# The opening of an encoder trunk in six parts of 1, 1, 1, 1, 2 and 2 feature blocks in place of four parts of 2

**Profiler page.** How to read it: one execution, slowest core, us unless ns; L and a number is a source line. 1 busy time by engine, 2 the same in 40 slices (tenths; PEclk the granted TensorE clock), 3 DMA queues, 4 the chain that set the end, 5 groups by cost and what they waited for, 6 DMA issues and landing times.

```text
span 706.9 us, 9053 instructions
## 1 busy us (share of the span) xinstructions
PE 679.8 (96%) x3327; PEld 462.4 (65%) x3327; DVE 385.1 (54%) x785; ACT 152.1 (22%) x366; POOL 36.6 (5%) x35
## 2 busy tenths in 40 slices
PE   6999999999998999999989999999999999999997
PEld 4788788887746845534357878888876585554443
DVE  3765175756867755257361032867655367343934
ACT  3003322323002223111131112223220122321111
POOL 1000030020011000000000001100200000000000
PEclk8999999999999999999999999999999999999999
DMA  9999634686999789999999343367896926999996
GB/s 321 374 376 377 234 142 156 241 341 257 399 401 407 282 282 349 396 368 392 389 393 393 140 164 120 120 237 295 349 345 236 406 96 206 363 360 379 396 389 230
DMA packets 82039, 213.81 MB, mean 302 GB/s; under 512 B 7550, under 2 KB 16836, under 8 KB 76872
## 3 DMA queue, kind: packets, MB, share of 16 engines
q1 hardware_dynamic: 78864, 211.57, 79.8%
q10 hardware_dynamic: 3128, 1.63, 0.9%
HBM read 212.13 MB, written 1.05 MB: 302 GB/s over the span
## 4 chain that ended last, share of the span: by engine, by line
PE 84%; DMA 7%; DVE 3%; SPq 2%; ACT 2%; issue 1%; ACTq 1%; POOL 0%; DVEq 0%; POOLq 0%
PE psum L1890 27%; PE psum L2312 12%; PE psum L2161 7%; PE psum L2345 5%; PE psum L2174 4%; PE psum L1835 4%; PE psum L1968 4%; PE psum L2225 4%; DMA ring<-in_w_e_down 3%; DMA ring<-in_w_o 2%; PE psum L2369 2%; SPq L649 2%; PE psum L2266 2%; PE psum L2120 2%; PE psum L2014 2%; PE psum L1953 2%
## 5 line engine op out<-in xcount | busy, mean ns | idle before, releaser
L1890 PE MATMUL psum<-hT,ring 128*128 128x256 f32 x768 | 169.9, 379 | 0.0
L1890 PEld LDWEIGHTS psum<-hT,ring 128*128 128x128 f32 x768 | 145.7, 190 | 20.5 <-issue 0.8
L2312 PE MATMUL psum<-ring,work 128*32 128x512 f32 (+2 forms) x448 | 85.4, 594 | 3.2 <-DVE work L1625 1.9
L2312 PEld LDWEIGHTS psum<-ring,work 128*32 128x32 f32 (+2 forms) x448 | 29.5, 129 | 56.9 <-issue 53.8
L1890 PE MATMUL psum<-work,ring 128*128 128x256 f32 x256 | 56.2, 380 | 1.9 <-DVE work L1409 1.1
L2161 PE MATMUL psum<-ring,work 128*128 128x512 f32 (+1 forms) x160 | 56.3, 509 | 1.5 <-DMA ring<-in_w_o 1.5
L1890 PEld LDWEIGHTS psum<-work,ring 128*128 128x128 f32 x256 | 48.4, 190 | 10.1 <-DVE work L1409 2.0
L2345 PE MATMUL psum<-ring,work 128*32 128x512 f32 (+2 forms) x256 | 51.7, 598 | 0.8 <-DMA ring<-in_w_e_down 0.8
L1425 DVE SCALAR_TENSOR_TENSOR work<-ring,c_act,work 128x2048 f32<-128x2048 f32 x21 | 49.6, 2361 | 2.3 <-DMA ring<-in_w_ada 2.1
L1835 PE MATMUL psum<-ident,work 128*128 128x128 f32 (+3 forms) x266 | 40.3, 282 | 7.4 <-POOL minus_half L724 2.9
L2161 PEld LDWEIGHTS psum<-ring,work 128*128 128x128 f32 x160 | 29.9, 190 | 26.7 <-issue 22.8
(11 more groups left out here) (253 smaller groups left out, 783.8 us busy)
## 6 DMA issues: line engine op xcount, KB each, us to landing
ring<-in_w_ada SPq DMA_DIRECT2D x20, 2048.0 KB, 9.3
ring<-in_w_in SPq DMA_DIRECT2D x12, 2048.0 KB, 13.7
ring<-in_w_e_down SPq DMA_DIRECT2D x16, 1024.0 KB, 10.0
ring<-in_w_e_gate SPq DMA_DIRECT2D x64, 256.0 KB, 6.1
ring<-in_w_e_up SPq DMA_DIRECT2D x64, 256.0 KB, 6.5
ring<-in_w_e_gate SPq DMA_DIRECT2D x24, 512.0 KB, 7.7
ring<-in_w_e_up SPq DMA_DIRECT2D x24, 512.0 KB, 9.3
ring<-in_w_e_down SPq DMA_DIRECT2D x24, 512.0 KB, 11.0
```

The costliest lines, as they stand in the source:

```text
L1890: ins = nc.tensor.matmul(psum[:, b, m * S:(m + 1) * S], w[:, q, a + m * P:a + (m + 1) * P], src[:, q, :], start=q == 0, stop=q == k - 1)
L2312: ins = nc.tensor.matmul(psum[k * width:(k + 1) * width, 4 + i % 2, :] .rearrange("p (g n) -> p g n", g=2), gathered(q, i * P + k * width, ...
```

**Starting point.**

| what | value |
|---|---|
| time, median of 3 runs | 709.86 us (709.63 to 710.25) |
| the profiled execution: its time, its span | 708.66 us, 706.9 us |
| TensorE, VectorE, ScalarE busy | 96%, 54%, 22% of the span |
| DMA in the first four slices of 17.7 us | 321, 374, 376, 377 GB/s |
| chain of waits: turns of x from | 8.86 us |
| chain of waits: first products, 16 of them | 12.59 us to 15.24 us |
| chain of waits: first unit's products from | 18.11 us |
| chain of waits: last product of the opening ends | 61.20 us |

**Reference program.**

```python
mod = jax.nn.silu(c) @ w_ada[l] + b_ada[l]          # c: (1, 1024), w_ada[l]: (1024, 6144)
sh1, sc1, gt1, sh2, sc2, gt2 = jnp.split(mod[:, None, :], 6, axis=-1)
h = rmsnorm(x, g_mix[l]) * (1 + sc1) + sh1          # x: (1, 256, 1024)
x = x + gt1 * mixer(h, ...)                         # begins with proj = h @ w_in[l]
...                                                 # then a routed mixture of experts
```

**Change tried.** The opening's eight blocks are divided 1, 1, 1, 1, 2, 2. The transfers keep their order, with smaller chunks for the single blocks. In single blocks shift and scale are scaled in one pass 256 wide; in pairs in two such passes, as before. The products of part 0 come ahead of the turns of the parameters and of x, and `first_columns(0)` between the two token tiles. In parts after the first, the next part's columns come ahead of unit 2 and not of unit 3. The keep-busy turns before the opening are 24 and not 18, and four more stand ahead of part 0. The wait of the transfers for the parameters comes one chunk later.

```diff
+    FIRST_PARTS = ((0, 1), (1, 2), (2, 3), (3, 4), (4, 6), (6, 8))
+    PAIRS_FROM = 4
+    LAST_PART = len(FIRST_PARTS) - 1
+    SUMS = (0, 1, 2, 3, 5, 7)
...
-        for i in range(4):
-            a = i * 2 * P
-            shift, scale = (w_ada[0, :, k * D + a:k * D + a + 2 * P].rearrange("(c p) n -> p c n", p=P) for k in range(2))
-            chunk(("ada", 0, i), [(C, 0, 0, shift), (C, 0, 2 * P, scale, first_scale_loaded[i])],
-                  first_sums(0, 2 * i) if i else ada_products_done(0))
-            chunk(("first", i), [(2, 0, 0, w_in[0, a:a + 2 * P, o_cc:o_cc + FIRST_COLS]
+        for i, (a, b) in enumerate(FIRST_PARTS):
+            n = (b - a) * P
+            shift, scale = (w_ada[0, :, k * D + a * P:k * D + b * P].rearrange("(c p) n -> p c n", p=P) for k in range(2))
+            chunk(("ada", 0, i), [(C, 0, 0, shift), (C, 0, n, scale) + ((first_scale_loaded[i - PAIRS_FROM],)
+                                                                       if i >= PAIRS_FROM else ())],
+                  first_sums(0, SUMS[i]) if i else ada_products_done(0))
+            chunk(("first", i), [(2, 0, 0, w_in[0, a * P:b * P, o_cc:o_cc + FIRST_COLS]
...
-                if n == 0:
+                if n == 1:
                     sp.wait_ge(params_loaded.sem, 16 * 6)
...
+            act.wait_ge(*ada_products_done(0))
+            nc.scalar.activation(ada_row[:, 0:2 * P], psum[:, 6, 0:2 * P], ACT.Identity).then_inc(first_row.sem, 1)
             for b in range(1, 4):
                 act.wait_ge(*xnT_ready(0, 1 if b == 1 else 3))
                 nc.scalar.activation(hT[:, 2 * b, :], psum[:, 2 + b // 2, b % 2 * S:(b % 2 + 1) * S], ACT.Identity) \
                     .then_inc(first_raw.sem, 1)
-            act.wait_ge(*ada_products_done(0))
-            nc.scalar.activation(ada_row[:, :], psum[:, 6, :], ACT.Identity).then_inc(first_row.sem, 1)
-            first_block(0)
-            first_block(1)
+                if b == 1:
+                    first_block(0)
+            first_block(2)
...
                 w = slot(("ada", 0, i), C)
-                for k in range(2):
+                for k in range(2 if i >= PAIRS_FROM else 1):
                     at = slice(k * 2 * P, (k + 1) * 2 * P)
...
-            first_modulation(0)
-            first_block(0)
-            for i in range(1, 4):
+            for i in range(1, LAST_PART + 1):
                 scale_first(i)
                 first_modulation(i)
-                first_block(i)
+                for q in range(*FIRST_PARTS[i]):
+                    if q % 2:
+                        first_block(q)
...
-            keep_busy(18, 7)
+            keep_busy(24, 7)
...
-            turn_x(0, 0, [0])
+            first_products()
             pe.wait_ge(params_loaded.sem, 16 * 6)
...
-            turn_x(0, 0, [1])
-            first_products()
+            turn_x(0, 0, [0])
             pe.wait_ge(*pick_ready(0))
             first_columns(0)
-            for i in range(4):
-                pe.wait_ge(*first_hT_act(0, i + 1))
-                pe.wait_ge(*first_hT_dve(0, i + 1))
+            turn_x(0, 0, [1])
+            keep_busy(4, 0)
+            for i, (a, b) in enumerate(FIRST_PARTS):
+                for q in range(a, b):
+                    pe.wait_ge(*(first_hT_dve if q % 2 else first_hT_act)(0, q // 2 + 1))
                 pe.wait_ge(*loaded(("first", i)))
                 if i:
                     first_latents(i)
...
                 if i == 0:
                     first_latents(i)
-                first_unit(i, 2)
-                if i < 3:
+                    first_unit(i, 2)
+                if i < LAST_PART:
                     first_columns(i + 1)
+                if i:
+                    first_unit(i, 2)
                 first_unit(i, 3)
```

More of the change, by code:

```diff
@@ L104, in trunk @@
     GATHER = ((0, 2), (2, 5), (5, PASSES))
+    FIRST_PARTS = ((0, 1), (1, 2), (2, 3), (3, 4), (4, 6), (6, 8))
+    PAIRS_FROM = 4
+    LAST_PART = len(FIRST_PARTS) - 1
+    SUMS = (0, 1, 2, 3, 5, 7)
+    ACC_AT = (None, 0, 2 * P, 4 * P, 8 * P, 12 * P)
+    PART_OF = [[i for i, (a, b) in enumerate(FIRST_PARTS) if a <= q < b][0] for q in range(C)]
     FIRST_BANKS = (6, 7, 0, 1, 3, 2, 5, 6)
@@ L219, in trunk @@
         ada_accs = (w_lat[:, 0:4 * BANK], part(3072, 4 * BANK))
-        first_acc = part(3072, 4, BANK)
-        first_odd = part(5128, 4, BANK)
+        first_acc = part(3072, 4 * BANK)
+        first_odd = part(5128, 4 * BANK)
         v_sb = part(9736, T, NH, VD)
@@ L314, in trunk @@
         last_rows_loaded = Signal(first_scale_loaded[0].sem, 16 * PASS_EXPERTS[-1])
-        first_sums = signal("first_rows_scaled_and_summed", 6)
+        first_sums = signal("first_rows_scaled_and_summed", 7)
         ada_scaled = signal("ada_rows_scaled")
@@ L525, in trunk @@
         FIRST_COLS = 2 * CW + LAT
-        for i in range(4):
-            a = i * 2 * P
-            shift, scale = (w_ada[0, :, k * D + a:k * D + a + 2 * P].rearrange("(c p) n -> p c n", p=P) for k in range(2))
-            chunk(("ada", 0, i), [(C, 0, 0, shift), (C, 0, 2 * P, scale, first_scale_loaded[i])],
-                  first_sums(0, 2 * i) if i else ada_products_done(0))
-            chunk(("first", i), [(2, 0, 0, w_in[0, a:a + 2 * P, o_cc:o_cc + FIRST_COLS]
+        for i, (a, b) in enumerate(FIRST_PARTS):
[5 more added lines that the diff above has]
+            chunk(("first", i), [(2, 0, 0, w_in[0, a * P:b * P, o_cc:o_cc + FIRST_COLS]
                                   .rearrange("(c p) n -> p c n", p=P))],
-                  first_units_done(0, i + 1) if i < 3 else unit_psum(0, 4))
+                  first_units_done(0, i + 1) if i < LAST_PART else unit_psum(0, 4))
         for l in range(L):
@@ L678, in _ @@
                 load(ring[:, n % RING, :], pieces, slot_loaded[n % RING])
-                if n == 0:
+                if n == 1:
                     sp.wait_ge(params_loaded.sem, 16 * 6)
                 for l in range(L):
-                    if n == (number["cc", l] if l else number["first", 3]):
+                    if n == (number["cc", l] if l else number["first", LAST_PART]):
                         if l:
@@ L845, in _, with first_block @@
                 square(row, 0, D, 0).then_inc(first_squares.sem, 1)
[L847 to L854, removed]
+            def first_block(q):
+                i = PART_OF[q]
+                act.wait_ge(*(first_gain(0, i + 1) if i < LAST_PART else gain_ready(0, 1)))
+                if q:
+                    act.wait_ge(*first_raw(0, q // 2))
+                nc.scalar.activation(hT[:, q, :], hT[:, q, :] if q else psum[:, 2, 0:S], ACT.Identity,
+                                     bias=sh_of(0, 0)[:, q:q + 1],
+                                     scale=gain[:, 0, 0, q:q + 1]).then_inc(first_hT_act.sem, 1)
+            act.wait_ge(*ada_products_done(0))
+            nc.scalar.activation(ada_row[:, 0:2 * P], psum[:, 6, 0:2 * P], ACT.Identity).then_inc(first_row.sem, 1)
             for b in range(1, 4):
@@ L870, in _ @@
                     .then_inc(late_loaded.sem, 16)
-            for i in range(2, 4):
-                first_block(i)
+            first_block(4)
+            first_block(6)
             load_bias(1)
@@ L1225, in first_modulation @@
                 ve.wait_ge(*first_picked(0, i + 1))
[L1226 to L1229, removed]
+                a, b = FIRST_PARTS[i]
+                here = slice(a, b)
+                both = mod_cols[:, 0, 0, :].rearrange("p (j c) -> p j c", j=2)[:, :, here]
+                bias = cols[:, B_FIRST:B_FIRST + 2 * C].rearrange("p (j c) -> p j c", j=2)[:, :, here]
+                link(nc.vector.tensor_tensor(both, psum[:, 7, 2 * a:2 * b].rearrange("p (j c) -> p j c", j=2),
                                              bias, ALU.add))
-                ready = first_gain if i < 3 else gain_ready
-                nc.vector.scalar_tensor_tensor(out=gain[:, 0, 0, pair], in0=sc_of(0, 0)[:, pair], scalar=1.0,
-                                               in1=col("g_mix", 0, 2 * i, 2), op0=ALU.add, op1=ALU.mult) \
+                ready = first_gain if i < LAST_PART else gain_ready
+                nc.vector.scalar_tensor_tensor(out=gain[:, 0, 0, here], in0=sc_of(0, 0)[:, here], scalar=1.0,
+                                               in1=col("g_mix", 0, a, b - a), op0=ALU.add, op1=ALU.mult) \
                     .then_inc(ready.sem, 1)
-                ve.wait_ge(*ready(0, i + 1 if i < 3 else 1))
+                ve.wait_ge(*ready(0, i + 1 if i < LAST_PART else 1))
             def scale_first(i):
                 w = slot(("ada", 0, i), C)
-                for k in range(2):
+                for k in range(2 if i >= PAIRS_FROM else 1):
                     at = slice(k * 2 * P, (k + 1) * 2 * P)
-                    acc = first_acc[:, i, at]
+                    own = slice(ACC_AT[i] + at.start, ACC_AT[i] + at.stop)
+                    acc, odd = first_acc[:, own], first_odd[:, own]
```

(47 more changed lines are left out.)

**After the run.** New time over old: 1.0108, so slower.

| | before | after |
|---|---|---|
| time, median (range) | 710.06 us (709.63 to 710.40) | 718.24 us (716.18 to 719.52) |
| ratio, 95% interval | | 1.0108 (1.0087 to 1.0129) |
| the profiled execution: time, span | 708.66, 706.9 us | 719.52, 717.7 us |
| first unit's products from | 18.11 us | 18.15 us |
| last product of the opening ends (chain) | 61.20 us | 71.88 us |

The changed kernel is slower by about 8 us. In the two profiled executions, which are 10.9 us apart, nearly the whole difference lies in the opening: it ends 10.7 us later, and what follows takes as long as before. (The profiled execution of after is the slowest of its four.)

The account below looks back on a forecast made before the run. The prediction took TensorE to bound the opening, from 18.11 to 61.20 us. Its terms, -2.5 us at the start and +3.0 us of stall, gave +0.5 us; with a little for the clock it forecast 710.5 us, range 708.0 to 712.6 us.

Parts of the forecast that it names:

- 2.5 us saved: At the opening's start: less waiting ahead of the first unit, which starts near 15.6 us, saving 2.5 us.
- 3.0 us of a new stall: Where parts go from one block to two: TensorE waits about 3.0 us for VectorE's modulation and pair scaling.
- After this the two engines take about 8 us each per pair: In the opening's pairs: TensorE and VectorE take about 8 us each, so the 3.0 us loss isn't won back.
- Smaller transfers cost nothing in themselves: Opening's transfers: never stated; the forecast applied the measured 321 to 377 GB/s to x and the smaller first part.
- A lower clock after the stall: Behind the new stall: a granted clock of 0.50 would add 1 to 1.5 us; only a little was counted.
- The rest of the program moves with it: After the opening: the rest starts from the opening's end and shifts with it; no size of its own.

**Why the prediction was wrong.**

The forecast was 710.5 us, +0.5 us made up of 2.5 us saved at the start and 3.0 us of a new stall, with at most 712.6 us. Measured were 718.24 us against 710.06 us before, ratio 1.0108 (1.0087 to 1.0129). The main cause is that the small chunks starve the ring of transfers. Each of five slots carries one block instead of two, so the transfers paused for TensorE's releases: 84 GB/s from 22 to 26 us and 130 GB/s from 30 to 34 us, where the kernel before moved 352 GB/s or more from 20 to 40 us. The weights of part 4 came at 38.46 us instead of by 29.38 us. With two single blocks sharing a slot, their transfers in the same order and sizes, the kernel took 712.15 us, ratio 1.0047 (1.0031 to 1.0063). A kernel with the same start and one block to a slot took 718.07 us, about 6 us more.

So the step that failed is the one that set the stall ahead of the first pair at 3.0 us: it took the weights as there when VectorE came for them, and left out which release each transfer waits for. The 2.5 us at the start weren't saved either, and about 3 us of half clock behind the stall were put at nearly nothing.

Point by point:

- **"2.5 us saved" at the start: wrong.** The forecast let the first unit start near 15.6 us, from data at about 10 us, with products, turns and columns behind them. It started at 18.15 us, against 18.11 us before. The first weights came at 10.80 us, TensorE had idled 2.60 us, the granted clock was 0.57 in the mean from 10 to 18 us (0.50 is the level of 1.2 GHz), and the eight turns of x took 1.95 us; at a clock of 1.00, in a kernel with a longer warm-up, they took 1.07 us. And the start wasn't worth its price in any case. With 36 warm-up turns instead of 24 the first unit started at 14.20 us at full clock, and the kernel still took 718.07 us. With the old order of turns and products, and six parts, it started at 17.48 us, and the kernel took 717.87 us.
- **A stall of "about 3.0 us" ahead of the first pair's columns: the step that failed. The mismatch in it is right, the late weights are missing from it.** The forecast looked at the bytes and the rate, and not at which release each transfer waits for. The stall was 6.87 us, and ahead of its scaling VectorE had waited 3.92 us for `w_ada`. With the transfers and slots of the kernel before under the six parts, VectorE waited for nothing there, and the stall was 2.85 us. So about 3 us is the mismatch of a modulation and a 6.9 us scaling under 4.9 us of products, as forecast, and about 4 us is late data. No run took the mismatch itself away, so its share is read from that stall.
- **"After this the two engines take about 8 us each per pair": misread for TensorE, and without effect.** The forecast's own figures give TensorE 9.7 us and 0.8 us of columns. With the transfers of before it took 8.97 us from the first pair's columns to the second's, without a wait. That the loss isn't won back holds.
- **Smaller transfers cost nothing in themselves: tacitly assumed, wrong.** With the pauses gone, but w_ada still in rows of 512 bytes, the transfers moved 348 and 312 GB/s from 18 to 22 and 22 to 26 us, and the data came at 32.59 us. With rows of 1024 bytes they moved 369 and 389 GB/s. Ahead of any pause, from 10 to 18 us, it was 322 GB/s in the changed kernel and 381 GB/s before. The number of transfers changed along with the rows, and was not tested apart. The Trainium skill, "DMA: Bandwidth & Descriptors", section Specifications, puts the least transfer for the full rate at 512 bytes; here 512-byte rows still fell short of rows twice as long by the rates just given, and the measurement decides.
- **A lower clock after the stall: seen, counted too low.** The forecast named 1 to 1.5 us and counted a little of it. After the stall the clock was 0.50 from 44 to 52 us. When 60 turns of an identity filled the stall (with 36 at the start) it stayed at 1.00, and the opening ended 3.05 us earlier in the trace than with the 36 alone; in time the gain, 718.07 to 716.61 us, is within the scatter. The Trainium skill, "TensorE: Matmul & The Clock Gate", section "What's actually happening", gives half clock as the state after idling; the trace agrees, with 0.50 behind the stall.
- **"The rest of the program moves with it": right.** From the opening's end to the span's end it is 645.7 us before and 645.8 us after.

The sum for the profiled executions: 7.4 us of stalls (6.87 and 0.49) and about 3 us of half clock make 10.4 us. Against them stands that the kernel before ran the start of its own part 0 at half clock: its first 16 products took 5.07 us, and 3.62 us at full clock, so 1.45 us that the changed kernel doesn't pay. That leaves about 9 us of the 10.7 us by which the opening ends later; the other 1.7 us were not followed up. They belong to the six parts rather than to the late data: with the transfers of before under the six parts the opening took 46.04 us from the first unit on, against 43.09 us before, and with its 2.85 us stall taken off there, and the 1.45 us of half clock before, about 1.6 us are left too.

**What to carry to other kernels.**

Cutting work into smaller chunks in a ring of fixed slots also cuts the bytes in flight: before trusting the same bytes to come at the same rate, write down for each transfer which release it waits for, and when that comes. An earlier start is worth nothing while a later hand-over is set by data that the start doesn't bring. Where the chunk size doubles, check the slower engine's time for the new chunk against the faster one's time for the old.

**What the runs showed of the hardware.**

- A keep-busy turn, a transpose of 128 by 128, ran in 115 ns (30 in 3.44 us) at full clock in the stall, about half of the 228 ns of the first ones in the kernel before (18 in 4.10 us, where the granted clock was also given as 1.00). The same 24 turns took between 4.21 and 5.06 us in different runs. Such turns hold the clock: with 60 of them in 6.71 us and next to nothing else on TensorE, it stayed at 1.00.
- After 6.87 us of idling TensorE was at half clock until about 52 us, well after it had taken up work at 45.45 us. With the transfers of before under the six parts it idled 2.85 us, and the clock stayed at 1.00; with shared slots it idled 3.55 us, and the clock was 0.50 from 41 to 44 us. The length of a stall alone doesn't decide: the kernel before idled 1.63 us ahead of the turns of x, and the clock was 0.50 from 12 to 14 us; with the old order under the six parts it idled 1.53 us there, and the clock was 1.00 from 10 to 18 us.
